# Two chunks of a feed-forward computed together in its first stage, slice by slice of the input

## The chip, the cores and the metric

The kernel runs as one program on 8 NeuronCores of one Trainium2 chip (two dies of four cores). Each core has its own inputs and outputs and the cores do not talk to each other. The time of a run is that of its slowest core, in device microseconds; a kernel's time is the median of its runs.

## The reference

One layer of an encoder is applied to 1024 frames of a prompt and to 32 frames of a running stream. Only the first feed-forward matters here; with x of 1024 columns and 2816 hidden units:

```python
def rms_norm(x, g):
    xf = x.astype(jnp.float32)
    y = xf * lax.rsqrt(jnp.mean(xf * xf, axis=-1, keepdims=True) + RMS_EPS)
    return (y * g.astype(jnp.float32)).astype(x.dtype)

def swiglu(x, w_gate, w_up, w_down):
    return (jax.nn.silu(x @ w_gate) * (x @ w_up)) @ w_down

h = x + 0.5 * rms_norm(swiglu(rms_norm(x, ff1_pre_g), ff1_w_gate, ff1_w_up, ff1_w_down), ff1_post_g)
```

After it come attention of two kinds, a second feed-forward and a last norm. All is float32.

## The kernel before

**The work of a core.** Each core computes the first feed-forward for 1024 frames, held as columns (`SLOTS`), with the model's 1024 rows in 8 slices of 128 (`KC`; `KH` = 4 of them are a row block). The 2816 hidden units are 22 chunks of 128 (`HIDDEN`). A float32 product is made of three products of TensorE (`split3`, L983): each operand is cut into a high part, made by ScalarE (`..._high`, `input_hi`), and a low part, what is left, made by VectorE (`..._low`, `input_lo`); high by high, high by low and low by high are added up in a bank of PSUM. Every operand so passes DMA, ScalarE, VectorE, TensorE.

**Blocks.** x is cut in blocks B11, B12 (slices 0 to 3; first and second half of the columns, `tile(0)`, `tile(1)`) and B21, B22 (slices 4 to 7). A chunk's gate weights are A11 (slices 0 to 3) and A12 (4 to 7), its up weights A21 and A22. From chunk 2 on (`FIRST`) a chunk is done in seven products instead of eight, by sums of operands: S1 to S4 of the weights, T1 to T4 of x. Each product is 4 slices by 3 = 12 matmuls of 128 x 128 by 128 x 512 (`product`, L990). It needs its weights (`op_ready`), its x blocks (`op_lo_x`) and a free bank: S2, S4 and S3 add on to a bank whose content ScalarE must have copied first, as the part g0, u1 or g1 of the chunk (`copied`).

**The first two chunks** need no sums, so they run while these are made: 8 x 2 x 2 x 3 = 96 matmuls each. `chunk_0` takes slice by slice, in each 6 for the gate and 6 for the up half, in banks 4 to 7; `chunk_1` follows in the same banks, each free when chunk 0's part is copied. The up half of chunk 1 has the norm's sums in its middle: `input_sums` (L1017) adds up the squares of x over its rows by a product with ones, float32, and lambda's sum of two columns. The root (`input_root`, L1602) and the gate's scaling (`first_gate`), silu and `first_hide` follow from it.

**Order.** Each engine's order is written out by hand, as one list per engine: `first_chunks` and `chunk_first` on ScalarE (L1707, L1762), the main list of VectorE (L2401) with its `chunk_first` (L2295), the loads of SyncE's queue (L858). Each engine takes its list strictly in order; an instruction that waits holds up all that is behind it. `chunk_first`, for chunk 2, is not touched by the change. On ScalarE it begins

```python
                c, n = FIRST, FIRST + 1
                copy_out(c, "u1")
                gate_silu(c, 0)
                op_high(n, "A11")
                op_high(n, "A12")
                copy_out(c, "g1")
```

and on VectorE with `gate_sum(c, 0)`, which the silu above waits for, and then `op_add(n, "S1")`. The last lines of VectorE's list ahead of it are the low parts of S3 and A22, `first_hide` of chunk 0 twice, the four low parts of T4 and `first_hide` of chunk 1 twice. SyncE loads chunk 3's weights in the order A22, A12, A11, A21 once A22 of chunk 2 has its low part (L753).

**Ahead of it all** TensorE does 16 rounds of small products with ones (`WARM_FIRST`): eight with a float32 product, eight with two fp32r products. They compute nothing that is used.

## Time and profile before

| | |
|---|---|
| time, median of 3 runs | 1069.04 us (1068.27 to 1070.42) |
| the profiled execution's own time | 1068.96 us |
| its span on the slowest core, core 0 | 1067.2 us |
| spans of the eight cores | 1063.8 to 1067.2 us |
| TensorE busy, core 0 | 1050.2 us |
| first product of chunk 2 starts, core 0 | 58.44 us |

Times within the execution are us from the start of the core's span. A line of a timeline gives start, duration, engine, line of the kernel, operation, what is written and read, shape, and in brackets how long the engine was idle before it and what ended that. Neighbours of one kind are drawn together (x4). A matmul's duration is longer than its distance from the next, since matmuls overlap; the pace is read from the starts.

### The profile page before, as it was taken

The numbers are of one execution on the slowest core, as the hardware profiler recorded it, in microseconds if no ns is written. First come the engines' busy times: TensorE is split into PE (matmuls) and PEld (weight loads), VectorE is DVE, ScalarE is ACT, GpSimd is POOL, SyncE is SP. The second block draws the span as 40 slices with busy tenths as digits, with TensorE's granted clock in tenths as the row PEclk, the third lists the DMA queues.
The fourth block names the chain that finished last, engine by engine and source line by source line (L and its number), as shares of the span: only waits on it lengthen the run. The fifth ranks groups of instructions, "written<-read, shape, count | busy, mean of one in ns | idle before, by whom it ended". The sixth has DMA issues, their size and how long they took to land.

```text
span 1067.2 us, 15455 instructions; the slowest of 8 cores (1063.8 to 1067.2 us)
## 1 busy us (share of the span) xinstructions
PE 1050.2 (98%) x5876; PEld 907.1 (85%) x5876; DVE 687.9 (64%) x1187; ACT 465.0 (44%) x814; POOL 7.5 (1%) x13
## 2 busy tenths in 40 slices
PE   8999999999999999999999999999999999999996
PEld 7788888888888888888888878988899888899996
DVE  5977687787878768745646698766656456551223
ACT  6863334333343343545656665544443343420011
POOL 0000000000000000000000000200000000000000
PEclk8999999999999999999999999999999999999998
DMA  8615165465556345899989871241220210999950
GB/s 253 224 69 184 63 217 178 149 206 173 192 168 199 127 139 178 220 292 290 223 243 223 220 187 41 70 134 47 90 67 9 77 48 4 303 330 324 326 186 21
DMA packets 67976, 178.62 MB, mean 167 GB/s; under 512 B 7872, under 2 KB 10048, under 8 KB 64960
## 3 DMA queue, kind: packets, MB, share of 16 engines
q1 hardware_dynamic: 67904, 177.64, 54.9%
q8 instruction: 47, 0.77, 0.3%
q14 instruction: 25, 0.20, 0.1%
HBM read 143.76 MB, written 33.85 MB: 166 GB/s over the span
## 4 chain that ended last, share of the span: by engine, by line
PE 95%; DVE 2%; DMA 1%; ACT 1%; issue 0%; SPq 0%; DVEq 0%
PE ps L984 20%; PE ps L985 20%; PE ps L986 20%; PE ps L1161 16%; PE ps L1320 7%; PE ps L1338 4%; PE ps L1134 2%; PE ps L1189 1%; PE ps L1300 1%; PE ps L1226 1%; DMA a_raw<-wu 1%; DMA x_f<-kept_a 1%; PE ps L1288 0%; PE ps L1255 0%; DVE ym L657 0%
## 5 line engine op out<-in xcount | busy, mean ns | idle before, releaser
L984 PE MATMUL ps<-operands_a,op_hi 128*128 128x512 f32 x352 | 137.8, 391 | 1.0 <-DVE operands_a L2105 0.5
L985 PE MATMUL ps<-operands_a,op_hi 128*128 128x512 f32 x352 | 137.5, 390 | 0.0
L986 PE MATMUL ps<-operands_a,op_lo 128*128 128x512 f32 x352 | 137.4, 390 | 0.0
L984 PE MATMUL ps<-ring_b_r,x 128*128 128x512 f32 x260 | 101.6, 391 | 1.0 <-ACT squares L1600 1.0
L986 PE MATMUL ps<-ring_b_r,x 128*128 128x512 f32 x260 | 101.2, 389 | 0.0
L985 PE MATMUL ps<-ring_b_r,x 128*128 128x512 f32 x260 | 101.2, 389 | 0.0
L1544 ACT ACTIVATE hidden<-ps 128x512 f32<-128x512 f32 x80 | 47.7, 597 | 117.7 <-PE ps L986 117.7
L984 PE MATMUL ps<-operands_b,op_hi 128*128 128x512 f32 x240 | 93.4, 389 | 0.0
L985 PE MATMUL ps<-operands_b,op_hi 128*128 128x512 f32 x240 | 93.4, 389 | 0.0
L986 PE MATMUL ps<-operands_b,op_lo 128*128 128x512 f32 x240 | 93.4, 389 | 0.0
L1161 PE MATMUL ps<-x,wh 128*128 128x512 f32 x256 | 80.2, 394 | 1.8 <-DVE values L2503 1.8
L1320 PE MATMUL ps<-ym,w 128*128 128x132 f32 x704 | 80.4, 277 | 0.4 <-DVE ym L2758 0.2
L1320 PEld LDWEIGHTS ps<-ym,w 128*128 128x128 f32 x704 | 79.6, 190 | 1.1 <-DVE ym L2758 0.8
L984 PEld LDWEIGHTS ps<-operands_a,op_hi 128*128 128x128 f32 x352 | 66.3, 188 | 15.6 <-DVE op_lo L2022 1.2
L1527 ACT ACTIVATE op_hi<-op_sum 128x512 fp32r<-128x512 f32 x80 | 49.3, 630 | 67.4 <-DVE op_sum L2044 67.3
L986 PEld LDWEIGHTS ps<-operands_a,op_lo 128*128 128x128 f32 x352 | 66.3, 188 | 13.8
L985 PEld LDWEIGHTS ps<-operands_a,op_hi 128*128 128x128 f32 x352 | 66.4, 189 | 13.7
L2133 DVE TENSOR_TENSOR ring_b_r<-ring_b,ring_b_r 128x512 fp32r<-128x512 f32 x65 | 44.8, 690 | 46.3 <-ACT ring_b_r L1595 46.2
L1161 PE MATMUL ps<-wh,x 128*128 128x256 f32 x384 | 70.3, 284 | 0.0
L2127 DVE TENSOR_TENSOR x<-x_f,x 128x512 fp32r<-128x512 f32 x77 | 52.7, 689 | 20.1 <-ACT x L1589 19.9
L1161 PEld LDWEIGHTS ps<-wh,x 128*128 128x128 f32 x384 | 59.7, 191 | 0.4 <-issue 0.4
L984 PEld LDWEIGHTS ps<-ring_b_r,x 128*128 128x128 f32 x260 | 48.8, 188 | 11.7 <-issue 1.6
(313 smaller groups left out, 2053.6 us busy)
## 6 DMA issues: line engine op xcount, KB each, us to landing
ring_b<-kept_b SPq DMA_DIRECT2D x65, 256.0 KB, 5.2
down_raw<-wd SPq DMA_DIRECT2D x22, 512.0 KB, 8.3
kept_b<-sums_t SPq DMA_DIRECT2D x11, 1024.0 KB, 5.8
kept_a<-sums_s SPq DMA_DIRECT2D x11, 1024.0 KB, 7.8
x_f<-kept_a SPq DMA_DIRECT2D x44, 256.0 KB, 5.7
w<-wg SPq DMA_DIRECT2D x22, 512.0 KB, 18.1
w<-wu SPq DMA_DIRECT2D x22, 512.0 KB, 18.5
w<-wd SPq DMA_DIRECT2D x22, 512.0 KB, 13.9
```

Source lines behind the costliest of these rows:

```text
L984: pe.matmul(out, wa, xa, start=start, stop=False, skip_group_check=True)
L985: pe.matmul(out, wa, xb, start=False, stop=False, skip_group_check=True)
L986: return pe.matmul(out, wb, xa, start=False, stop=stop, skip_group_check=True)
L1134: last = pe.matmul(v_bank(0, t), xa[:, k, t * P:(t + 1) * P], wa[:, 2:4, k, :], start=k == 0 and n == 0 and t % 2 == 0, stop=k == KC - 1 a ...
L1161: last = pe.matmul(out, lhsT, rhs, start=(k, n) == todo[0], stop=(k, n) == todo[-1])
L1189: last = pe.matmul(S, tri[:, which, :], part[:, s.slot, of * MQ2:(of + 1) * MQ2], start=start and part is sph, stop=False, skip_group_chec ...
L1320: last = pe.matmul(ps[:, gate_bank(c) + j, 0:MQ], w2[:, slot, k, :], ym[:, k, :], start=k == 0, stop=k == KC - 1)
L1338: last = pe.matmul(ps[:, DOWN_BANKS[d], 0:MQ], w2[:, slot, j, :], hid[:, c, :], start=c == 0, stop=c == HIDDEN - 1)
L1527: act.activation(op_hi[:, op_slot(op), :, :], op_fp32(c, op), ACT.Copy).then_inc(op_hi_ready, 1)
L1544: act.activation(h_part(c, part), ps[:, chunk_bank(c, PRODUCT[op][0]), :], ACT.Copy).then_inc(copied, 1)
L2127: dve.tensor_tensor(lo, raw_a, hi.bitcast(F32), ALU.subtract).then_inc(a_low, 1)
L2133: dve.tensor_tensor(lo, raw_b, hi.bitcast(F32), ALU.subtract).then_inc(b_low, 1)
```

## The change

The first row block of chunks 0 and 1 is computed together: for each of the slices 0 to 3, both halves of the columns, both chunks, gate and up, 24 matmuls, in all eight banks (`first_rows`, chunk 0 in banks 0 to 3 and chunk 1 in 4 to 7). The second row block follows chunk by chunk (`second_rows`). For this the weights of the first row block come in a new layout `w_first`, by slices: 128 rows of 4 x 128 (gate and up of chunk 0, gate and up of chunk 1); slice 0 is loaded in two pieces (0a for chunk 0, 0b for chunk 1). x's first half of slice 0 is now the first load, and pieces of one semaphore wait for the one before.

The norm's sums move from the middle of chunk 1's up half to behind the first product of chunk 2, into banks 2 and 3; lambda's sum goes alone ahead of chunk 1's last part, into bank 0. Chunk 2's products are in the order A11, S1, A12, S2, S4, S3, A22 instead of A11, A12, S1, S2, S4, S3, A22. On ScalarE the copies of chunk 1, the high parts of T3 and the copy of g0 of chunk 2 are now ahead of the root; on VectorE the low parts of T3 move behind those of chunk 2's first five operands. The loads of chunk 2's A11 and A21 go between the two halves of the eight loads of x's rows, and that of A12 of chunk 2 waits for one part less. Of the small products with ones the fp32r ones are 6 instead of 16.

```diff
-WARM_FIRST, WARM_NORM = 16, 7
-FIRST_SPLITS = [(0, "A11"), (0, "A21"), (0, "A12"), (0, "A22"), (1, "A11"), (1, "A12"), (1, "A21"), (1, "A22")]
-
-FIRST_PRODUCTS = 7
+WARM_FP32, WARM_FIRST, WARM_NORM = 8, 11, 7
+FIRST_SLOT = ["S2", "S4", "A11", "S3"]
+SLICES = {"0a": (0, slice(0, 2)), "0b": (0, slice(2, 4)), "1": (1, slice(0, 4)), "2": (2, slice(0, 4)), "3": (3, slice(0, 4))}
+FIRST_SPLITS = list(SLICES) + [(0, "A12"), (0, "A22"), (1, "A12"), (1, "A22")]
+SLICE_LOADS = {"0a": 16, "0b": 16, "1": 32, "2": 32, "3": 48}
+
+FIRST_PRODUCTS = 5
...
-FIRST_PROGRAM = ["A11", "A12", "S1", "S2", "S4", "S3", "A22"]
-SECOND_ORDER = ["A11", "S1", "S2", "S4", "A12", "S3", "A22"]
+FIRST_PROGRAM = ["A11", "S1", "A12", "S2", "S4", "S3", "A22"]
+SECOND_ORDER = ["A11", "S1", "A12", "S2", "S4", "S3", "A22"]
...
+SUM_BANKS = [BANK_Z - 4, BANK_V - 4]
...
+def first_bank(c, part):
+
+    return FIRST_BANK[part] - (0 if c else 4)
...
+            def load_slices(piece):
+                k, parts = SLICES[piece]
+                n = SLICE_LOADS[piece]
+                landed_in = {"0a": a11_in, "0b": a21_in, "1": a11_in, "2": a21_in, "3": a11_in}[piece]
+                if n > 16:
+                    sp.wait_ge(landed_in, n - 16)
+                sp.dma_start(slice_place(op_sum, piece).rearrange("p a c -> p (a c)"),
+                             w_first[k, :, parts.start * P:parts.stop * P]).then_inc(landed_in, 16)
...
-            load_a11(0)
+            sp.dma_start(x_raw[:, 0, tile(0)], xT[0, :, tile(0)]).then_inc(x_in[0], 16)
             sp.dma_start(gains[:], gains_d).then_inc(gains_in, 16)
-            sp.dma_start(x_raw[:, 0, tile(0)], xT[0, :, tile(0)]).then_inc(x_in[0], 16)
+            load_slices("0a")
+            load_slices("0b")
             sp.dma_start(x_raw[:, 0, tile(1)], xT[0, :, tile(1)]).then_inc(x0_second, 16)
-            load_a21(0)
-            sp.wait_ge(a11_in, 16)
-            load_x(1)
-            sp.wait_ge(x_in[0], 16)
-            for k in range(2, KH):
+            for k in range(1, KH):
+                load_slices(str(k))
                 load_x(k)
             load_second("A12", 0)
             load_second("A22", 0)
...
-            load_a11(1)
-            load_a21(1)
             load_second("A12", 1)
             load_second("A22", 1)
-            for b in range(NB):
+            for b in range(NB // 2):
                 load_rows(b)
             load_a11(2)
             load_a21(2)
+            for b in range(NB // 2, NB):
+                load_rows(b)
             load_second("A12", 2)
             load_second("A22", 2)
             load_down(0)
...
                 elif c == FIRST:
-                    pe.wait_ge(ln_done, 1)
-                    pe.wait_ge(lam_exp, 1)
+                    pe.wait_ge(copied, copy_n(0, "u1"))
+                    if op == "A11":
+                        pe.wait_ge(lam_exp, 1)
+                    elif op in ("A12", "A22"):
+                        pe.wait_ge(ln_done, 1)
...
+            def lam_sums():
+
+                pe.wait_ge(ones_ready, 1)
+                pe.wait_ge(copied, copy_n(0, "u1"))
+                pe.wait_ge(lam_prod, 1)
+                pe.matmul(ps[:, 0, 0:2], ones[0:HD, :], lamp[:], start=True, stop=True).then_inc(in_sums, 1)
...
             def input_sums():
 
-                pe.wait_ge(ones_ready, 1)
                 pe.wait_ge(diag_ready, 1)
                 for t in range(NT):
-                    pe.matmul(bank_pairs[0][:, t, :], ones[:], rstd[:, tile(t)], start=True, stop=True)
-                pe.wait_ge(lam_prod, 1)
-                pe.matmul(bank_pairs[1][:, 0, 0:2], ones[0:HD, :], lamp[:], start=True, stop=True).then_inc(in_sums, 1)
...
+                    last = pe.matmul(ps[:, SUM_BANKS[t], :], ones[:], rstd[:, tile(t)], start=True, stop=True)
+                last.then_inc(in_sums, 1)
...
+            def first_rows():
+
+                for k in range(KH):
+                    slot = op_slot(FIRST_SLOT[k])
+                    for t in range(NT):
                         pe.wait_ge(op_lo_x, X_SPLIT_N[f"B1{t + 1}", k])
-                    hi, lo = x_operand(f"B{row + 1}{t + 1}", k)
-                    last = split3(pe, ps[:, FIRST_BANK[f"{part}{t}"], :], hi_w[:, k, :], lo_w[:, k, :], hi, lo,
-                                  start=(row, k) == (0, 0), stop=(row, k) == (1, KH - 1))
-                return last
-
-            def chunk_0():
-                for k in range(KH):
-                    for part, op in (("g", "A11"), ("u", "A21")):
-                        if k == 0:
-                            pe.wait_ge(op_ready, first_n(0, op))
-                        last = first_slice(0, part, op, 0, k)
+                        for c in range(FIRST):
+                            if t == 0:
+                                pe.wait_ge(op_ready, first_n(("0a", "0b")[c] if k == 0 else str(k)))
+                            for j, part in enumerate("gu"):
+                                i = 2 * c + j
+                                last = first_products(c, part, t, 0, k, op_hi[:, slot, i, :], op_lo[:, slot, i, :])
                 last.then_inc(product_done, 1)
...
+            def second_rows():
+
+                for c in range(FIRST):
+                    for part, op in (("g", "A12"), ("u", "A22")):
+                        pe.wait_ge(op_ready, first_n((c, op)))
+                        if (c, part) == (1, "u"):
+                            lam_sums()
+                        hi_w, lo_w = first_parts(c, op)
                         for k in range(KH):
-                            last = first_slice(1, part, op, row, k)
+                            if (c, part) == (0, "g"):
+                                pe.wait_ge(op_lo_x, X_SPLIT_N["B22", k])
+                            for t in range(NT):
+                                last = first_products(c, part, t, 1, k, hi_w[:, k, :], lo_w[:, k, :])
                         last.then_inc(product_done, 1)
-                        if op == "A21":
-                            input_sums()
...
-                for w in ([ones] if n < WARM_FIRST // 2 else [ones_r, ones_r]):
+                for w in ([ones] if n < WARM_FP32 else [ones_r, ones_r]):
                     pe.matmul(ps[:, 3, 0:P], w[:], w[:], start=True, stop=True)
-            chunk_0()
-            chunk_1()
+            first_rows()
+            second_rows()
             for c in range(FIRST, HIDDEN):
                 for op in program(c):
                     product(c, op)
+                    if (c, op) == (FIRST, "A11"):
+                        input_sums()
...
             def first_chunks():
-                first_high(0, "A11")
                 act.wait_ge(gains_in, 16)
-                for j in range(KH):
+                input_hi("B11", 0)
+                slices_high("0a")
+                slices_high("0b")
+                input_hi("B12", 0)
+                slices_high("1")
+                for j in range(1, KH):
                     input_hi("B11", j)
                     input_hi("B12", j)
-                    if j:
-                        input_scale(j - 1)
-                    else:
-                        first_high(0, "A21")
+                    if j + 1 < KH:
+                        slices_high(str(j + 1))
+                    input_scale(j - 1)
                 first_high(0, "A12")
                 first_high(0, "A22")
                 input_scale(KH - 1)
...
-                for op in ("A11", "A12", "A21", "A22"):
+                for op in ("A12", "A22"):
                     first_high(1, op)
                 for j in range(KH):
                     input_hi("T1", j)
+                row_square(0)
+                row_square(1)
                 for part in FIRST_COPIES[:2]:
                     first_copy(0, part)
-                for n, block in enumerate(("T2", "T3", "T4")):
-                    row_square(2 * n)
-                    row_square(2 * n + 1)
-                    if n == 1:
-                        for part in FIRST_COPIES[2:]:
-                            first_copy(0, part)
-                    if n < 2:
-                        for j in range(KH):
-                            input_hi(block, j)
-                row_square(6)
-                row_square(7)
+                for j in range(KH):
+                    input_hi("T2", j)
+                row_square(2)
+                row_square(3)
+                for part in FIRST_COPIES[2:]:
+                    first_copy(0, part)
                 op_high(2, "A11")
+                for b in range(4, NB):
+                    row_square(b)
+                    if b == NB - 2:
+                        act.wait_ge(in_sums, 1)
+                        act.activation(lame[:], ps[:, 0, 0:2], ACT.Exp).then_inc(lam_exp, 1)
                 act.wait_ge(sq_ready, NB)
                 for part in FIRST_COPIES[:2]:
                     first_copy(1, part)
                 for op in SECOND_ORDER[1:5]:
                     op_high(2, op)
-                act.wait_ge(in_sums, 1)
-                act.activation(lame[:], bank_pairs[1][:, 0, 0:2], ACT.Exp).then_inc(lam_exp, 1)
+                for part in FIRST_COPIES[2:]:
+                    first_copy(1, part)
+                for j in range(KH):
+                    input_hi("T3", j)
+                copy_out(2, "g0")
                 input_root()
                 act.preload_act_table_set(SILU)
                 for t in range(NT):
                     gate_silu(0, t)
-                for part in FIRST_COPIES[2:]:
-                    first_copy(1, part)
                 op_high(2, "S3")
                 op_high(2, "A22")
                 for t in range(NT):
                     gate_silu(1, t)
-                copy_out(2, "g0")
                 for j in range(KH):
                     input_hi("T4", j)
...
-            first_low(0, "A11")
             dve.wait_ge(gains_in, 16)
-            for j in range(KH):
+            input_lo("B11", 0)
+            slices_low("0a")
+            slices_low("0b")
+            input_lo("B12", 0)
+            slices_low("1")
+            for j in range(1, KH):
                 input_lo("B11", j)
                 input_lo("B12", j)
-                if j:
-                    input_add("T1", j - 1)
-                else:
-                    first_low(0, "A21")
+                if j + 1 < KH:
+                    slices_low(str(j + 1))
+                input_add("T1", j - 1)
...
-            for block in ("T1", "T2", "T3"):
+            for block in ("T1", "T2"):
                 for j in range(KH):
                     input_lo(block, j)
+            op_low(2, "A11")
             for op in ("S1", "S2", "S4"):
                 op_add(2, op)
             row_diagonals()
-            for op in SECOND_ORDER[:5]:
+            for op in SECOND_ORDER[1:5]:
                 op_low(2, op)
+            for j in range(KH):
+                input_lo("T3", j)
             op_add(2, "S3")
...
+    first = [shared[n][c][:, :KH * P].reshape(P, KH, P) for c in range(FIRST) for n in ("wg1", "wu1")]
+    shared["w_first"] = np.stack(first, axis=2).transpose(1, 0, 2, 3).reshape(KH, P, 4 * P)
```

## Rows read from the trace of the kernel before

**Rows 1.** The page, busy time of each engine in us, share and count.

```profile
PE 1050.2 (98%) x5876; PEld 907.1 (85%) x5876; DVE 687.9 (64%) x1187; ACT 465.0 (44%) x814; POOL 7.5 (1%) x13
```

**Rows 2.** Cores: span and mean granted TensorE clock.

```profile
core 0: 1067.2 us, clock 0.994
...
core 6: 1063.8 us, clock 0.997
```

**Rows 3.** Timeline of TensorE, core 0: start us, us, instruction, idle before it.

```profile
4.57 2.73 PE L1347 MATMUL ps<-ones_r 128*128 128x128 f32 x16
7.78 0.47 PE L984 MATMUL ps<-operands_a,op_hi 128*128 128x512 f32 x1 [0.49 <-DVE operands_a L2105]
...
9.43 0.71 PE L984 MATMUL ps<-b,op_hi 128*128 128x512 f32 x1 [0.72 <-DVE b L2105]
...
11.48 0.79 PE L984 MATMUL ps<-operands_a,op_hi 128*128 128x512 f32 x1 [0.48 <-DVE op_lo L2022]
...
16.60 0.39 PE L984 MATMUL ps<-operands_a,op_hi 128*128 128x512 f32 x1
...
50.70 1.88 PE L1022 MATMUL ps<-rstd,ones 128*128 128x512 f32 x4
...
52.82 0.50 PE L984 MATMUL ps<-operands_a,op_hi 128*128 128x512 f32 x1
...
58.44 0.39 PE L984 MATMUL ps<-operands_a,op_hi 128*128 128x512 f32 x1
...
77.48 0.39 PE L984 MATMUL ps<-operands_a,op_hi 128*128 128x512 f32 x1
```

**Rows 4.** Windows, core 0: busy us of each engine, granted clock, DMA share, GB/s.

```profile
12.00:13.00 1.00, 1.00 (x4) 0.73 (x3) 0.08 (x1) 0.84 (x2) 0.00 (x0) 0.50 0.98 395
```

**Rows 5.** Timeline of ScalarE, core 0, the start.

```profile
6.05 0.72 ACT L1502 ACTIVATE operands_a<-x_raw,gains_sb 128x512 fp32r<-128x512 f32 x1 [1.85 <-DMA x_raw<-xT]
7.87 0.72 ACT L1502 ACTIVATE b<-x_raw,gains_sb 128x512 fp32r<-128x512 f32 x1 [1.10 <-DMA x_raw<-xT]
...
12.16 0.72 ACT L1502 ACTIVATE operands_a<-x_raw,gains_sb 128x512 fp32r<-128x512 f32 x1 [1.47 <-DMA x_raw<-xT]
```

**Rows 6.** Timeline of ScalarE, core 6, the start.

```profile
10.09 0.72 ACT L1502 ACTIVATE operands_a<-x_raw,gains_sb 128x512 fp32r<-128x512 f32 x1 [1.83 <-DMA x_raw<-xT]
```

**Rows 7.** Timeline of TensorE, core 6, the start.

```profile
21.29 0.47 PE L984 MATMUL ps<-operands_a,first_w 128*128 128x512 f32 x1 [1.15 <-DVE operands_a L2105]
```

**Rows 8.** Timeline of ScalarE, core 0, around chunk 2.

```profile
53.00 1.02 ACT L1604 ACTIVATE rstd<-ps 128x1024 f32<-128x1024 f32 x1
...
56.43 1.15 ACT L1611 ACTIVATE hidden<-hidden 128x512 f32<-128x512 f32 x2
...
59.61 0.63 ACT L1527 ACTIVATE op_hi<-op_sum 128x512 fp32r<-128x512 f32 x1
...
61.69 0.60 ACT L1544 ACTIVATE hidden<-ps 128x512 f32<-128x512 f32 x1
62.17 2.20 ACT L1495 ACTIVATE operands_b<-sums_b 128x512 fp32r<-128x512 f32 x4
66.86 0.60 ACT L1544 ACTIVATE hidden<-ps 128x512 f32<-128x512 f32 x1 [2.49 <-PE ps L986]
67.90 0.63 ACT L1611 ACTIVATE hidden<-hidden 128x512 f32<-128x512 f32 x1 [0.45 <-DVE hidden L2249]
69.43 0.63 ACT L1527 ACTIVATE op_hi<-a_raw 128x512 fp32r<-128x512 f32 x1 [0.89 <-DMA a_raw<-wg]
...
70.49 0.58 ACT L1544 ACTIVATE hidden<-ps 128x512 f32<-128x512 f32 x1
```

**Rows 9.** Timeline of VectorE, core 0, around chunk 2.

```profile
60.88 0.69 DVE L2076 TENSOR_TENSOR op_lo<-first_raw,op_hi 128x512 fp32r<-128x512 f32 x1
...
66.46 0.68 DVE L2247 TENSOR_TENSOR hidden<-ps,hidden 128x512 f32<-128x512 f32 x1
```

**Rows 10.** Timeline of SyncE's queue, core 0, chunk 3's first weights.

```profile
62.55 0.38 SPq L738 DMA_DIRECT2D a_raw<-wg  x1
```

More of the change, by code:

```diff
@@ L695, in first_parts, with slice_place @@
         def first_parts(c, op):
-            if c == 0 and op in ("A12", "A22"):
+            if c == 0:
                 return first_w[:, int(op == "A22"), 0, :, :], first_w[:, int(op == "A22"), 1, :, :]
-            slot = op_slot(({"A11": "S2", "A21": "S4"}, {"A11": "A11", "A12": "A12", "A21": "S3", "A22": "A22"})[c][op])
-            return op_hi[:, slot, :, :], op_lo[:, slot, :, :]
+            return op_hi[:, op_slot(op), :, :], op_lo[:, op_slot(op), :, :]
+        def slice_place(of, piece):
+            k, parts = SLICES[piece]
+            return of[:, op_slot(FIRST_SLOT[k]), parts, :]
         def first_fp32(c, op):
-            if op in ("A11", "A21"):
-                return a_raw[:, int(op == "A21"), :, :]
             return op_sum[:, op_slot(op), :, :] if c else first_raw[:, int(op == "A22"), 1, :, :]
@@ L1054, in chunk_1, with first_products @@
-            def chunk_1():
-                for part, ops in (("g", ("A11", "A12")), ("u", ("A21", "A22"))):
-                    for row, op in enumerate(ops):
-                        pe.wait_ge(op_ready, first_n(1, op))
+                    last = pe.matmul(ps[:, SUM_BANKS[t], :], ones[:], rstd[:, tile(t)], start=True, stop=True)
+                last.then_inc(in_sums, 1)
+            def first_products(c, part, t, row, k, hi_w, lo_w):
+                hi, lo = x_operand(f"B{row + 1}{t + 1}", k)
+                return split3(pe, ps[:, first_bank(c, f"{part}{t}"), :], hi_w, lo_w, hi, lo,
+                              start=(row, k) == (0, 0), stop=(row, k) == (1, KH - 1))
@@ L2415, in _ @@
                 input_lo("B22", j)
-            for op in ("A11", "A12", "A21", "A22"):
+            for op in ("A12", "A22"):
                 first_low(1, op)
```

72 lines of the change are left out of this document (32 added, 40 removed).

## The prediction

> **What bounds the kernel now.** The page of the profile first: TensorE is busy for 98% of the span [rows 1]. Time can then only be won where TensorE waits, runs at the lower clock, or does work that could go. The view by core comes next: the cores end within 3.4 us of each other, core 0 last and core 6 first [rows 2]. Then TensorE in order of time. On core 0 the first real product starts at 7.78 us, waits follow in the first slice, and the product at 11.48 waited for the low part of the up weights [rows 3]. From there twelve matmuls take 5.12 us, 0.427 each; from 16.60 to 50.70 there are 150 in 34.10 us, 0.227 each [rows 3]. The granted clock between is 0.50, so 1.2 against 2.4 GHz [rows 4]. The profiler's row gives 1.00 until the clock fell; the matmul's pace is the better witness. After 16.60 core 0 has no further TensorE wait in this stage.
>
> It is handy to state the start as one number, E: when full speed would have had to begin for what follows. On core 0, 168 matmuls are done at 50.70, so E = 50.70 − 168 × 0.227 = 12.6 us. ScalarE's rows tell why: its input is ready at 6.05 (slice 0, first half), 7.87 (second half) and 12.16 (slice 1) [rows 5], and chunk 0 alone has only 12 matmuls (2.7 us) per slice. Core 6 gets slice 1 at 10.09 [rows 6] but then loses 1.15 us before 21.29 [rows 7], waiting for the second row block of x, because chunk 0 is through the first one early. So the stage is bound by arrival of x, on every core.
>
> **What the change takes away.** With both chunks on each slice there are 24 matmuls, 5.4 us, per slice. Slice 1 need not be early: it must be there when slice 0 is through. The bytes ahead of slice 1 of x are equal in the two orders: two halves of x's slice 0, the gains, 512 KB of weights. From ScalarE's start on a half slice to TensorE's it takes 9.43 − 7.87 = 1.56 us [rows 3, 5]. Slice 1 is thus usable on core 0 at 12.16 + 1.56 = 13.7. By then slice 0 is through: its second half is usable at 7.87 + 1.56 = 9.4 and is 12 matmuls, ending at 12.2 at full pace. Left are 168 matmuls and the small lambda product: 13.7 + 38.1 + 0.3 = 52.1 for the first product of chunk 2, against 58.44 [rows 3]. Each later slice is 768 KB for 5.4 us of work, and 768 KB (the up weights and slice 1 of x) landed between 7.87 and 12.16, in 4.3 us, so no later slice is waited for. The wait of core 6 at 21.29 goes too, for the second row block is now wanted 10.9 us later.
>
> The clock. In the new order the same small waits stay (8.9 to 9.4, 12.2 to 13.7), and the warm-up is ten small matmuls shorter: six of the 16 that took 2.73 us from 4.57 are left, so it ends between 5.6 and 5.9, about when the first product can start (an estimate: piece 0a moves where x's first half was, which was there at 6.05, and is half its size). Below: 0. Above: all 24 matmuls of slice 0 at 0.427 from 6.2 on, ending at 16.5, 2.8 late. If the clock is low only in the first part, the 1.5 us ahead of slice 1 absorb it. I take 0.5, nearer the low end because half-speed work closes the very gaps that would hold the clock down: first product of chunk 2 at 52.6, a gain of 5.8.
>
> Arrival. The queue now issues slice 1 of the weights only when piece 0a has landed, ahead of x's slice 1. Below: x's slice 1 as early as on core 6, 2.1 earlier. Above: the queue runs dry for as long as one slice of x takes, 512 of the 768 KB in 4.3 us, 2.9 later. I take 0: what is queued by then (0b and x's second half, 384 KB) is worth 2.1 us at that rate.
>
> **What it adds after that.** Write b for the start of chunk 2's first product A11. A product is 12 matmuls, 2.72 us (77.48 − 58.44 is seven of them [rows 3]).
>
> *The sums*, 2.1 us with lambda [rows 3], are 1.8 without. They stood ahead of b and now stand behind A11: nothing won, +1.8 in the count from b. S1 covers the logarithm: that ends at b + 5.7, A12 wants it at b + 7.25. Without S1 between, it would cost 1.2.
>
> *ScalarE's tail.* Before, the logarithm began at 53.00, 5.4 us before b [rows 8]. Now it can begin only when the sums are there: b + 2.72 + 1.9 = b + 4.6. The order behind it is written out by hand and unchanged: logarithm, exponential and table load to the first silu, 56.43 − 53.00 = 3.43; two silus, two highs (S3, A22), two silus: 59.61 to 61.69 is 2.08 for four, so 3.1 for six; four highs of T4, 2.1; the copy of u1, 0.6 [rows 8]. So u1 is copied at b + 13.9. TensorE's S4 waits for that copy and wants it after A11, sums, S1, A12, S2: b + 12.7. Before, ScalarE sat idle 2.49 us ahead of the same copy [rows 8]. **A new wait of 1.3 us at S4.** One page of the Trainium skill bears on this, "ScalarE: Activation LUTs", section "What ACT_TABLE_LOAD costs": a switch of table costs 1.28 us plus about as much again for a drain, 2.66. The rows do not agree: exponential and load together end 3.43 us after the logarithm's start, which leaves no room for the drain, and it is the rows that are used. By the page S4 would wait 2.7 us and the result be 1.4 later.
>
> *What comes behind the copy.* S3 waits for the copy of g1, which on ScalarE stands behind silu(2,0) and two highs. silu(2,0) waits for VectorE's gate sum of chunk 2, behind the low of A22, two hides, four lows of T4, two hides: 60.88 to 66.46, then 1.4 to the silu at 67.90 [rows 8, 9]. A22's high now starts at b + 9.6, its low at b + 10.4, the silu at b + 17.3. Silu 0.53, two highs 1.06, copy 0.58 [rows 8]: g1 is there at b + 19.5. S4 ended at b + 14.0 + 2.7 = b + 16.7. **A second wait of 2.9 us at S3.** Before, g1 was copied at 71.07 and wanted at 72.0.
>
> *Chunk 3's load* hangs on A22's low as well: A11's was issued at 62.55 and used at 69.43 after a wait of 0.89 [rows 8, 10]. Now it leaves near b + 12.0. Below: 0, if it takes under 5.8 us. Above: 6.9 us again, landing 1.1 after the high wants it. I take 0.5, between.
>
> After that S3 and A22 run to b + 25.0. Chunk 3's A11 is wanted there, and its parts are ready near b + 21 (load at b + 18.9 at the latest, then the up weights' load, one sum, one low). The x rows 4 to 7 and A22 of chunk 2 are loaded later; the squares and S1's sum that want them run some 3 us ahead of need, and their price without that cover would be what the load is late. The A11 product's new waits (lambda, u1 of chunk 0) are met 5 and 9 us early.
>
> **The sum.** −5.8 (start) + 1.8 (sums behind b) + 1.3 (S4) + 2.9 (S3) + 0.5 (load) = +0.7 us. The profiled execution's own time is 1068.96 (span 1067.2, 1.8 around it), 0.1 under the median 1069.04: 1069.7 us.
>
> **Rivals.**
> 1. *No late chain.* The copies come in time, because VectorE and ScalarE catch up where I stack their rows end to end. Then 4.7 goes: 1065.0. It speaks for it that ScalarE is 44% busy; against it, each link of the chain depends on the one before and none has slack. It decides, as faster, once less than 1.9 of the 4.7 is left. 12%.
> 2. *Earlier arrival.* x's slice 1 lands like core 6's on all: 2.1 less, 1067.6, and with an undisturbed clock 1067.1; to be clearly faster it needs 2.9 less. 20%, half of it under the bound of 0.2%.
> 3. *Starved queue*, slower: the pieces wait for landings, run dry, and slice 1 is 2.9 later: 1072.6. It is clearly slower from 1.4 late. For: the loads of the start are late on every core, and pieces 0a and 0b are cut into rows of 1 KB, twice as many rows for the same bytes. 13%.
> 4. *The clock falls* between the slices or stays low from the shorter warm-up: 2.3 more, 1072.0. For: core 0's clock fell after waits of 0.49 and 0.72 us [rows 3, 4]; against: the waits left are 0.5 and 1.5 us between stretches of 2.7. The Trainium skill's "TensorE: Matmul & The Clock Gate", section "HAM oscillation — how this bites in real kernels", says that waits for the next slice bring back the low clock at every slice; by that rule the pace would be low again at slices 1 to 3. The trace agrees for the first slices only. 15%.
> 5. The forecast, 40%, itself within 1068.2 to 1071.2.
>
> Both waits and start gain are nearly equal and opposite, so within 0.2% (2.1 us, about what this kernel's measurement can tell from no change) gets the forecast and half of 2 and a little of 4: 52%; faster 22%, slower 26%. Range, down to rivals 2 and 1's upper part and up to 3: 1066.3 to 1072.6.
>
> **What would show it.** Right: first product of chunk 2 near 52.6 on the slowest core; S4 of chunk 2 waiting about 1.3 us on ScalarE's copy and S3 about 2.9; 0.427 pace in the first slices brief. Wrong: waits of TensorE on low parts of slice 1 to 3 (rival 3), a clock of 0.50 past 17 us (4), or S4 and S3 without a wait (1).

## The result and the profile after

The changed kernel takes 1071.05 us (median of 19 runs, lowest 1069.96) against 1069.04 before. The ratio is 1.0020, with an interval of 95% from 1.0013 to 1.0027. That is 2.0 us more: little, but the interval leaves out no change. All ratios here leave out the runs in which the cores of a die show a lower granted clock and take some per cent longer. The profiled execution took 1070.39 us, 1.4 more than the profiled one of before.

The cores of the changed kernel, span and granted clock, answer to [rows 2]:

```profile
core 0: 1068.3 us, clock 0.995
...
core 4: 1068.6 us, clock 0.995
...
core 6: 1067.8 us, clock 0.995
```

Core 4 is now last. Its TensorE in order of time answers to [rows 3] (start, us, instruction, idle before it). `split3` is now L1013 to L1015, the sums are L1060:

```profile
4.57 1.52 PE L1381 MATMUL ps<-ones_r 128*128 128x128 f32 x6
6.30 0.76 PE L1013 MATMUL ps<-operands_a,op_hi 128*128 128x512 f32 x1 [0.21 <-DVE op_lo L2059]
...
10.28 0.50 PE L1013 MATMUL ps<-operands_a,op_hi 128*128 128x512 f32 x1
...
13.81 0.39 PE L1013 MATMUL ps<-operands_a,op_hi 128*128 128x512 f32 x1
...
55.15 1.88 PE L1060 MATMUL ps<-rstd,ones 128*128 128x512 f32 x4
...
66.40 0.47 PE L1013 MATMUL ps<-operands_a,op_hi 128*128 128x512 f32 x1 [1.16 <-issue]
71.92 0.76 PE L1013 MATMUL ps<-operands_b,op_hi 128*128 128x512 f32 x1 [2.52 <-DVE op_lo L2120]
...
79.10 0.39 PE L1013 MATMUL ps<-operands_a,op_hi 128*128 128x512 f32 x1
```

The row at 13.81 is slice 1, and it has no wait. The row at 66.40 is the first matmul of S4, the one at 71.92 that of S3, and 79.10 is chunk 3's A11. The sums stand behind chunk 2's A11 of 12 matmuls, so that A11 starts at b = 55.15 − 2.72 = 52.43. From b to chunk 3 it takes 26.67 us; in the kernel before it was 19.04 [rows 3]. The 6.0 us won at the start are thus more than spent by the time chunk 3 starts, 27 us later.

The clock around S3, core 4, answers in kind to [rows 4] (window, its length, busy us of PE, PEld, DVE, ACT and POOL, granted clock, DMA share, GB/s). Below it stand the first rows of S3 on core 4, and S3's first row and chunk 3's on core 3, which waited as long and kept its clock:

```profile
70.00:72.00 2.00, 0.08 (x1) 0.11 (x1) 1.84 (x3) 2.00 (x5) 0.00 (x0) 0.98 0.71 287
72.00:74.00 2.00, 2.00 (x5) 1.63 (x6) 1.90 (x4) 0.98 (x2) 0.00 (x0) 0.50 0.00 0
...
76.00:78.00 2.00, 2.00 (x11) 1.61 (x10) 1.30 (x4) 1.38 (x3) 0.00 (x0) 1.00 0.00 0
```

```profile
72.48 0.63 PE L1014 MATMUL ps<-operands_b,op_hi 128*128 128x512 f32 x1
72.91 0.63 PE L1015 MATMUL ps<-operands_b,op_lo 128*128 128x512 f32 x1
```

```profile
71.54 0.47 PE L1013 MATMUL ps<-operands_b,op_hi 128*128 128x512 f32 x1 [2.55 <-DVE op_lo L2120]
...
77.10 0.39 PE L1013 MATMUL ps<-operands_a,op_hi 128*128 128x512 f32 x1
```

On core 4 TensorE stands still for most of 70 to 72, and behind that the clock is 0.50, which is 1.2 GHz: the matmuls start 0.43 us apart (72.48 and 72.91), not 0.227. The 24 matmuls of S3 and A22 take 79.10 − 71.92 = 7.18 us there and 77.10 − 71.54 = 5.56 us on core 3. So the fall costs 1.6 us.

ScalarE, core 4, answers to [rows 8]. L1565, L1577 copy parts of a chunk; L1637 begins the root; L1531, L1560 make high parts; L1644 is silu:

```profile
52.62 1.09 ACT L1565 ACTIVATE hidden<-ps 128x512 f32<-128x512 f32 x2 [1.26 <-PE ps L1015]
53.59 2.19 ACT L1531 ACTIVATE operands_b<-sums_b 128x512 fp32r<-128x512 f32 x4
...
57.07 1.03 ACT L1637 ACTIVATE rstd<-ps 128x1024 f32<-128x1024 f32 x1 [0.80 <-PE ps L1060]
...
59.20 1.28 ACT L1790 ACT_TABLE_LOAD   x1
60.49 1.16 ACT L1644 ACTIVATE hidden<-hidden 128x512 f32<-128x512 f32 x2
...
63.64 2.18 ACT L1531 ACTIVATE operands_b<-sums_b 128x512 fp32r<-128x512 f32 x4
65.72 0.58 ACT L1577 ACTIVATE hidden<-ps 128x512 f32<-128x512 f32 x1
69.67 0.63 ACT L1644 ACTIVATE hidden<-hidden 128x512 f32<-128x512 f32 x1 [3.38 <-DVE hidden L2293]
70.21 0.61 ACT L1560 ACTIVATE op_hi<-a_raw 128x512 fp32r<-128x512 f32 x1
70.73 0.61 ACT L1560 ACTIVATE op_hi<-second_raw 128x512 fp32r<-128x512 f32 x1
71.25 0.57 ACT L1577 ACTIVATE hidden<-ps 128x512 f32<-128x512 f32 x1
```

Read it backwards from S3. The bank that S3 wants is copied at 71.25. That copy stands behind two highs and silu(2,0), and the silu waited 3.38 us for VectorE. Ahead of it the copy of u1 runs at 65.72, and S4 started when it was done. Between 52.62 and 66.30 ScalarE is idle for 0.80 us only; before, it had 2.49 us to spare ahead of that copy [rows 8]. The trace puts S3's wait down to VectorE's low part (L2120), which was long made; the copy ends last.

VectorE, core 4, answers to [rows 9] (L2120 low of A22, L2283 hides, L2147 lows of T4, L2291 and L2293 chunk 2's gate sum):

```profile
62.81 0.69 DVE L2120 TENSOR_TENSOR op_lo<-first_raw,op_hi 128x512 fp32r<-128x512 f32 x1
63.41 1.29 DVE L2283 TENSOR_TENSOR hidden<-hidden 128x512 f32<-128x512 f32 x2
64.62 2.49 DVE L2147 TENSOR_TENSOR operands_b<-sums_b,operands_b 128x512 fp32r<-128x512 f32 x4
67.03 1.29 DVE L2283 TENSOR_TENSOR hidden<-hidden 128x512 f32<-128x512 f32 x2
68.23 0.69 DVE L2291 TENSOR_TENSOR hidden<-ps,hidden 128x512 f32<-128x512 f32 x1
```

SyncE issues chunk 3's A11 at 64.48 where it was 62.55 [rows 10]:

```profile
64.48 0.38 SPq L760 DMA_DIRECT2D a_raw<-wg  x1
```

Its high at 70.21 has no DMA wait any more (0.89 before [rows 8]).

Two things scatter over the cores and hide small effects. One is the start: the sums begin between 53.3 and 55.2 us. The other is a wait late in the first feed-forward, near 620 us, mostly for a square on ScalarE behind a late reload; it is in the kernel before too (0.96 us on its core 0) and differs from core to core and profile to profile. On core 6 of the changed kernel:

```profile
621.32 0.47 PE L1013 MATMUL ps<-ring_b_r,x 128*128 128x512 f32 x1 [1.70 <-ACT squares L1633]
```

So the comparisons below use two figures that leave both out. The **stretch** of a core is the time from the start of its sums to chunk 3's first product; on core 4 it is 79.10 − 55.15 = 23.95 us. The **tail** is the core's end, minus the start of the sums, minus the late wait (on core 7 of the changed kernel this is 1.34 us, put down to VectorE). Smallest and largest are over the eight cores of one profile:

| kernel | ratio to before (95%) | sums start, mean | stretch, smallest to largest | tail, mean | cores whose clock falls behind S3 |
|---|---|---|---|---|---|
| changed kernel | 1.0020 (1.0013 to 1.0027) | 54.6 | 22.3 to 24.0 | 1011.7 | 4 |
| u1_early | 1.0029 (1.0019 to 1.0040) | 54.8 | 23.8 to 25.4 | 1013.2 | 8 |
| g1_early | 0.9982 (0.9973 to 0.9992) | 54.5 | 19.5 | 1008.2 | 0 |
| both_early | 0.9972 (0.9961 to 0.9984) | 55.3 | 18.1 | 1007.1 | 0 |
| both_again | 0.9977 (0.9965 to 0.9988) | 54.8 | 18.1 | 1006.8 | 0 |
| filled_wait | 1.0010 (1.0001 to 1.0019) | 55.2 | 22.3 to 22.5 | 1011.2 | 0 |
| u1_filled | 1.0010 (1.0000 to 1.0021) | 55.4 | 22.5 | 1011.2 | 0 |
| warm_16 | 0.9974 (0.9964 to 0.9984) | 54.9 | 18.1 | 1007.1 | 0 |
| rows_back | 0.9976 (0.9967 to 0.9986) | 55.1 | 18.1 | 1006.7 | 0 |
| x_ahead | 0.9967 (0.9954 to 0.9980) | 54.7 | 18.1 | 1006.9 | 0 |
| x_ahead_warm | 0.9968 (0.9957 to 0.9979) | 55.0 | 18.1 | 1007.1 | 0 |

Sums_first has its sums in another place; its ratio is 1.0006 (0.9995 to 1.0016), and less the 2.72 us of the A11 that now follows the sums its stretch is 21.4 to 23.9 and its tail 1011.3, with the clock falling on 5 cores.

In the changed kernel itself the stretch is 22.3 us on three of the four cores without a fall (22.7 on core 1, which waits 2.87 us at S3), and 23.7 to 24.0 on the four with one: 1.4 to 1.6 us apart. The tails are 1010.6 to 1011.1 and 1012.3 to 1012.8.

### The profile page after: what moved, and what is told of

The parts are those of the page before. It is cut to its first block, busy times and chain, and to the rows that moved or that the text cites. A ratio compares the mean times of both kernels' runs of the same rounds, so it can differ in the third digit from the quotient of the medians.

```text
span 1068.6 us, 15439 instructions; the slowest of 8 cores (1065.0 to 1068.6 us)
## 1 busy us (share of the span) xinstructions
PE 1049.6 (98%) x5866; PEld 907.1 (85%) x5866; DVE 688.5 (64%) x1188; ACT 464.7 (43%) x815; POOL 7.5 (1%) x13
## 4 chain that ended last, share of the span: by engine, by line
PE 94%; DVE 2%; ACT 1%; DMA 1%; issue 1%; DVEq 0%; SPq 0%; ACTq 0%
PE ps L1013 20%; PE ps L1014 20%; PE ps L1015 20%; PE ps L1195 16%; PE ps L1354 7%; PE ps L1372 4%; PE ps L1168 2%; PE ps L1223 1%; PE ps L1334 1%; PE ps L1260 1%; DMA x_f<-kept_a 1%; PE ps L1322 0%; PE ps L1289 0%; DMA gains_sb<-gains 0%; DVE ym L677 0%
## 5 line engine op out<-in xcount | busy, mean ns | idle before, releaser
L1013 PE MATMUL ps<-operands_a,op_hi 128*128 128x512 f32 x352 | 138.6, 394 | 1.4 <-issue 1.2
L1015 PE MATMUL ps<-operands_a,op_lo 128*128 128x512 f32 x352 | 137.8, 391 | 0.0
L1013 PE MATMUL ps<-ring_b_r,x 128*128 128x512 f32 x260 | 101.7, 391 | 1.0 <-ACT squares L1633 1.0
L1015 PE MATMUL ps<-ring_b_r,x 128*128 128x512 f32 x260 | 101.3, 390 | 0.0
L1577 ACT ACTIVATE hidden<-ps 128x512 f32<-128x512 f32 x80 | 47.7, 596 | 115.5 <-PE ps L1015 115.5
L1013 PE MATMUL ps<-operands_b,op_hi 128*128 128x512 f32 x240 | 94.3, 393 | 2.5 <-DVE op_lo L2120 2.5
L1015 PE MATMUL ps<-operands_b,op_lo 128*128 128x512 f32 x240 | 93.9, 391 | 0.0
L1013 PEld LDWEIGHTS ps<-operands_a,op_hi 128*128 128x128 f32 x352 | 66.6, 189 | 15.8 <-issue 2.2
L1015 PEld LDWEIGHTS ps<-operands_a,op_lo 128*128 128x128 f32 x352 | 66.5, 189 | 14.0
L1560 ACT ACTIVATE op_hi<-op_sum 128x512 fp32r<-128x512 f32 x80 | 49.3, 629 | 66.7 <-DVE op_sum L2088 66.7
L1622 ACT ACTIVATE x<-x_f 128x512 fp32r<-128x512 f32 x77 | 48.0, 630 | 25.4 <-DMA x_f<-kept_a 15.6
```

The costliest lines, as they stand in the source:

```text
L1013: pe.matmul(out, wa, xa, start=start, stop=False, skip_group_check=True)
L1015: return pe.matmul(out, wb, xa, start=False, stop=stop, skip_group_check=True)
L1560: act.activation(op_hi[:, op_slot(op), :, :], op_fp32(c, op), ACT.Copy).then_inc(op_hi_ready, 1)
L1577: act.activation(h_part(c, part), ps[:, chunk_bank(c, PRODUCT[op][0]), :], ACT.Copy).then_inc(copied, 1)
L1622: act.activation(hi, raw_a, ACT.Copy).then_inc(a_high, 1)
```

## Experiments: the two waits

**u1_early.** The copy of u1 stands ahead of T4's four highs.

```diff
@@ first_chunks, ScalarE
                 for t in range(NT):
                     gate_silu(1, t)
+                copy_out(2, "u1")
                 for j in range(KH):
                     input_hi("T4", j)
@@ chunk_first, ScalarE
-                copy_out(c, "u1")
                 gate_silu(c, 0)
```

> The changed kernel with ScalarE's copy of u1 of chunk 2 taken ahead of the four high parts of T4. Theory (the two waits are one chain: S3 waits for g1, g1 for the silu, the silu for VectorE's gate sum, whatever S4 does): S4's wait of 1.2 us goes, S3's grows from 2.5 to about 3.8, the time stays at 1071.0 (ratio to before 1.002), or 0.3 more because the low clock comes on more cores. Rival (the waits are separate): S3's wait stays 2.5 and the time falls by 1.2 to 1069.8 (ratio 1.0008).

S4's wait is gone, and the whole of it and a little more stands at S3 (4.12 to 4.47 us; VectorE's lows of T4, which wait for the highs that the copy now stands ahead of, start 0.15 later). On core 7 (TensorE, then the windows):

```profile
71.72 0.77 PE L1013 MATMUL ps<-operands_b,op_hi 128*128 128x512 f32 x1 [4.21 <-issue]
```

```profile
70.00:72.00 2.00, 0.28 (x1) 0.30 (x2) 1.35 (x3) 2.00 (x5) 0.00 (x0) 0.75 0.37 151
72.00:74.00 2.00, 2.00 (x6) 1.52 (x5) 1.90 (x4) 0.77 (x2) 0.00 (x0) 0.50 0.01 2
74.00:76.00 2.00, 2.00 (x6) 1.62 (x5) 1.97 (x4) 0.72 (x2) 0.00 (x0) 0.50 0.00 0
76.00:78.00 2.00, 2.00 (x6) 1.52 (x6) 1.77 (x3) 1.19 (x3) 0.00 (x0) 0.54 0.00 0
```

The low clock now holds to 76 us and beyond, and it comes on every core. Making one of two waits for the same late engine vanish won nothing. The rest became one longer gap and the clock paid for it: the stretch is 23.8 to 25.4 us in place of 22.3 to 24.0. The ratio, 1.0029, is above the changed kernel's, but their intervals overlap.

**g1_early.** The copy of g1 stands right behind that of u1, and VectorE's gate sum of chunk 2, which the silu waits for, goes ahead of the hides.

```diff
@@ chunk_first, ScalarE
                 copy_out(c, "u1")
+                copy_out(c, "g1")
                 gate_silu(c, 0)
                 op_high(n, "A11")
                 op_high(n, "A12")
-                copy_out(c, "g1")
@@ VectorE's list
             op_low(2, "A22")
+            gate_sum(2, 0)
             for t in range(NT):
                 first_hide(0, t)
@@ chunk_first, VectorE
-                gate_sum(c, 0)
```

> The changed kernel with the gate sum of chunk 2 ahead of chunk 0's hides on VectorE and the copy of g1 directly behind that of u1 on ScalarE. Theory: S3's wait goes (g1 is copied about 0.6 us after u1, while S4 runs for 2.7), and with it the low clock behind it; S4's wait of 1.2 stays. 2.5 to 2.8 for the wait and 1.6 for the clock less: 1066.8 (ratio 0.998). Rival (chunk 3's loads or operands are what TensorE would wait for next): at most half of it, 1069 (ratio 1.000), with a wait at chunk 3's first product.

ScalarE and TensorE of core 0:

```profile
65.61 1.05 ACT L1577 ACTIVATE hidden<-ps 128x512 f32<-128x512 f32 x2
66.56 0.62 ACT L1644 ACTIVATE hidden<-hidden 128x512 f32<-128x512 f32 x1
69.46 0.63 ACT L1560 ACTIVATE op_hi<-a_raw 128x512 fp32r<-128x512 f32 x1 [2.28 <-DMA a_raw<-wg]
```

```profile
66.28 0.47 PE L1013 MATMUL ps<-operands_a,op_hi 128*128 128x512 f32 x1 [1.16 <-issue]
```

S4 waits as before, S3 not at all, and the clock stays up on all cores. The high of chunk 3's A11 now waits 2.28 us for its load and TensorE does not notice. The ratio falls by 0.0038, 4.1 us. The stretch is 19.5 us on every core: 2.8 less than on the cores of the changed kernel that kept their clock, and 4.4 less than on those that lost it. So S3's wait cost 2.8 us, 0.3 more than the idle time in the trace, and the fall of the clock 1.6.

**both_early** has both edits.

> Both moves together. Theory: no wait of TensorE between the first slice and chunk 3, so the whole gain of the start is left less nothing: 1071.05 - 1.2 - 2.6 - 1.6 = 1065.6 (ratio 0.9968). Rival (a part of the 5.8 us of the start is handed back by other things further on, since cores that end last also wait in the down stage): 1067.5 or more (ratio 0.9985), with the same starts of chunk 3 as the theory has.

No wait is left between the sums and chunk 3. The stretch is 18.1 us on every core, 1.4 less than in g1_early, which is the cost of S4's wait, and the tail is 4.6 us shorter than the changed kernel's (1007.1 against 1011.7). This version beats both kernels: 0.9972, and 0.9977 in a second set of runs. That lies between the theory's 0.9968 and the rival's 0.9985, and the rival is right in part: some is handed back at the wait near 620 us. It is 0.3 us on average over the cores of the kernel before, 0.9 in both_early and 0.5 in both_again. On core 4 of both_early it is 2.27 us, and the clock is 0.50 behind it too (620 to 622 us).

## Experiments: the clock behind a wait

**filled_wait.** The wait stays and TensorE works in it, on a bank that nothing reads any more; the output is unchanged.

```diff
@@ product
+                if (c, op) == (FIRST, "S3"):
+                    for n in range(10):
+                        pe.matmul(ps[:, BANK_X, :], ones_r[:], x_operand("B11", 0)[0], start=True, stop=True)
                 pe.wait_ge(op_ready, low_n(c, op))
```

> The changed kernel with ten products of 128x512 with ones, of no use, ahead of S3 of chunk 2, where TensorE waits 2.5 us: 2.3 us of work in the wait, nothing else moved. Theory (1.6 us of the result are the clock that the wait brings down): no 0.50 clock behind S3 on any core, S3 starts when it did, and the slowest cores gain 1.6 to 1.7: 1069.4 (ratio 1.0003). Rival (the slow products behind the wait come from something else, such as VectorE's or the loads' traffic, or the wait is the whole price): no change, 1071.0 (ratio 1.002).

Core 0, TensorE and one window:

```profile
68.60 2.50 PE L1023 MATMUL ps<-operands_a,ones_r 128*128 128x512 f32 x10
71.28 0.47 PE L1013 MATMUL ps<-operands_b,op_hi 128*128 128x512 f32 x1 [0.18 <-issue]
```

```profile
72.00:74.00 2.00, 2.00 (x10) 1.62 (x10) 1.90 (x4) 0.64 (x1) 0.00 (x0) 1.00 0.00 0
```

No core loses its clock behind S3, and the stretch is 22.3 to 22.5 us on all eight, which in the changed kernel only cores without a fall had. The ratio, 1.0010, lies between theory and rival, and its interval overlaps the changed kernel's. Only four cores had the fall, and a kernel's time is that of its slowest core, which in this profile is one that started late (core 3, sums at 56.96) or lost its clock elsewhere (core 7, near 622 us).

**u1_filled** puts fourteen such products in the longer wait of u1_early, where every core had the fall.

> u1_early with fourteen products of ones by x (128x512 each, 3.2 us, into bank 4, which nothing reads any more) set on TensorE ahead of chunk 2's S3, where u1_early waits 4.1 us and the clock then falls on all eight cores. The output is as before. If the low clock behind the wait is a price of its own (1.7 us where it holds for 3.4 us, 3.4 where it holds for 6.8), the start of chunk 3 comes earlier by that on every core: 1.7 to 3.4 us less than u1_early, ratio 0.9997 to 1.0013. Rival: the wait is what costs and the clock only shows it: 1.0029 again, or more if the products of ones run into the wait's end.

```profile
67.39 3.43 PE L1023 MATMUL ps<-operands_a,ones_r 128*128 128x512 f32 x14
71.67 0.47 PE L1013 MATMUL ps<-operands_b,op_hi 128*128 128x512 f32 x1 [0.85 <-DVE op_lo L2123]
```

```profile
74.00:76.00 2.00, 2.00 (x10) 1.65 (x10) 1.97 (x4) 1.30 (x3) 0.00 (x0) 1.00 0.00 0
```

(Both of core 2.) The stretch goes from 23.8 to 25.4 us to 22.5 on every core, and the ratio from 1.0029 to 1.0010, 2.0 us. The copy comes no earlier, S3 starts no earlier, and the kernel is faster. The low clock is a price of its own, which was the theory.

## Experiments: did the moved sums make the tail late?

**sums_first.**

```diff
@@ TensorE
+            input_sums()
             for c in range(FIRST, HIDDEN):
                 for op in program(c):
                     product(c, op)
-                    if (c, op) == (FIRST, "A11"):
-                        input_sums()
@@ first_chunks, ScalarE
-                copy_out(2, "g0")
                 input_root()
                 act.preload_act_table_set(SILU)
+                copy_out(2, "g0")
```

> The changed kernel with one part taken back: the norm's sums stand ahead of chunk 2's A11 again, and on ScalarE the root and the table load stand ahead of the copy of g0. My theory now is that the tail is late because ScalarE has work without a gap from the copies of chunk 1's up half at 52.6 us to the copy of u1 at 65.7, with only 0.8 us idle ahead of the logarithm (after, core 4). Taking the sums forward then wins these 0.8 us and no more: u1 copied at b + 13.1, S4 waits about 0.4, S3 about 2.5 again, its low clock stays: -0.8 us against the changed kernel, ratio 1.001 to 1.0015. The rival is the working of my prediction, which hung the chain on the sums: logarithm 2.7 us earlier, all behind it too, both waits together 1.0 in place of 3.7 and no fall of the clock: -4.4 us, ratio 0.998.

Core 7 has its sums at 52.42, so they start just where core 4 of the changed kernel starts A11:

```profile
64.81 0.58 ACT L1576 ACTIVATE hidden<-ps 128x512 f32<-128x512 f32 x1
68.76 0.63 ACT L1643 ACTIVATE hidden<-hidden 128x512 f32<-128x512 f32 x1 [3.37 <-DVE hidden L2292]
69.93 0.63 ACT L1559 ACTIVATE op_hi<-a_raw 128x512 fp32r<-128x512 f32 x1 [0.54 <-DMA a_raw<-wg]
```

```profile
65.49 0.47 PE L1013 MATMUL ps<-operands_a,op_hi 128*128 128x512 f32 x1 [0.27 <-issue]
71.67 0.60 PE L1013 MATMUL ps<-operands_b,op_hi 128*128 128x512 f32 x1 [3.17 <-issue]
```

The copy of u1 comes 65.72 − 64.81 = 0.9 us earlier and S4's wait shrinks to 0.27, but S3's grows to 3.17 and its first matmul is only 0.25 earlier. On this core a third thing ends last in between: the load of chunk 3's A11, ahead of the copy of g1 in ScalarE's list, 0.54 late. Cores 3 and 7 alone have that (waits of 3.43 and 3.17); on the six others S3 waits 2.44 to 2.62. On the three cores with neither a late load nor a fall behind S3 the stretch, less A11, is 21.4 us against 22.3: 0.9 less, the theory's 0.8. The ratio, 1.0006, is 1.5 us under the changed kernel's and far from the rival's 4.4 (0.998). So the place of the sums has a small part in the late chain. The main part is ScalarE's own list: about 13 us of work from the end of chunk 1 to the copy of u1. TensorE reaches that point 6 us sooner than before, and ScalarE, which had idled there, no longer can.

## Experiments: the start

These are tried on both_early, where no wait behind hides what they do. **warm_16** has the warm-up of the kernel before.

```diff
-WARM_FP32, WARM_FIRST, WARM_NORM = 8, 11, 7
+WARM_FP32, WARM_FIRST, WARM_NORM = 8, 16, 7
```

> both_early with the warm-up of the kernel before: 16 instead of 6 small matmuls behind the 8 in fp32. In the profiles of the changed kernel and its variants about one core in four runs its first nine matmuls of slice 0 at 0.427 us in place of 0.227, which is 2.0 us, and the sums then start near 55 us. Theory 1: the short warm-up causes that; with 16 no core shows the pace of 0.427 in slice 0, the first product starts at 7.5 instead of 6.3, and slice 0 ends at 13.0 to 13.4, when slice 1 is usable: the sums of the slowest core stay at 54.5 to 55.2, ratio 0.997 as both_early. Theory 2 (arrival rules, and the waits inside slice 0 bring the low clock whatever went ahead): the low pace shows on some cores later in slice 0, as in the kernel before, and the result is 1 to 2 us above both_early, 0.998 to 0.999.

The low pace is nearly gone: one core shows it, for four matmuls (at 8.02 us). With the short warm-up 14 of 64 cores (the changed kernel and the seven variants with it so far) ran six to nine matmuls of slice 0 at the 0.427 pace. The time is the same, 0.9974, and the sums start at 54.9 on average as without it. The first product comes later (6.4 to 8.0 us instead of 5.7 to 7.4), which would cost what the clock gives; the two are not told apart here.

A low pace further on is another matter. On four cores of the variants (core 6 of both_early, core 3 of filled_wait, core 5 of sums_first, core 0 of u1_filled) TensorE waited 2.05 to 2.30 us within slice 0 or ahead of slice 1, the clock was 0.50 behind it, and their sums are the last of their profiles. Core 7 of u1_filled waited 2.35 us at slice 1 and kept its clock.

**rows_back** loads the x rows 4 to 7 ahead of chunk 2's weights again.

> both_early with the load order of the x rows taken back: rows 4 to 7 are loaded ahead of chunk 2's gate and up weights, as in the kernel before. The prediction costed this move at nothing, since squares and diagonals run ahead of need. Theory: no effect either way, 0.997 as both_early, within 0.5 us. Rival: chunk 2's first weights are then 2 us later, ScalarE's high of A11 stands in front of the squares, and all of ScalarE's work of the tail shifts: up to 2 us slower, 0.999.

0.9976, mean tail 1006.7: no effect, as the prediction costed it.

**x_ahead** takes slice 1 of x out from behind a landing wait; **x_ahead_warm** adds the long warm-up; **both_again** stands beside them.

```diff
@@ SyncE's queue
-            for k in range(1, KH):
+            load_x(1)
+            load_slices("1")
+            for k in range(2, KH):
                 load_slices(str(k))
                 load_x(k)
```

> both_early with slice 1 of x loaded ahead of slice 1 of the weights, so that SyncE issues it near 3.0 us, right behind x's second half of slice 0, and does not first wait for the landing of weight piece 0a (in the profiles so far it goes out at 5.0 to 5.7 us). Theory: the queue runs short there (the DMA engines are 75 to 85% busy from 2 to 6 us), so slice 1 of x lands 1 to 2 us earlier, TensorE's waits at slice 1 (0.3 to 2.3 us, on about half of the cores) go, and the sums start at 53.0 to 54.5 instead of 54.8 to 57.5 on cores without the low pace in slice 0: 0.5 to 1.5 us, ratio 0.9955 to 0.997. Rival, that the bytes set it whatever their order: the weights of slice 1 then land later by what x gains, or piece 0b and x's second half land later since they share the engines with more bytes; the same waits stand in another place and the ratio stays 0.997 to 0.998.

> x_ahead with the warm-up of 16 small matmuls in place of 6 (as in warm_16). Theory: the low pace in slice 0 (14 of 64 cores with the short warm-up, 1 of 8 with the long one) goes, at the price of a first product at 6.5 to 7.3; if slice 1 is early, that later first product is no longer hidden: sums at 54.0 to 55.0 on all cores, ratio 0.996 to 0.997, and with less spread over the cores than x_ahead. Rival: no difference from both_early, 0.997 to 0.998.

> both_early once more, beside the two others on the same chip: 0.9972 again, 0.9965 to 0.998.

SyncE's issue of slice 1 of x, core 0, in both_again and then in x_ahead, and below it what x_ahead's ScalarE waits for instead:

```profile
5.47 0.43 SPq L858 DMA_DIRECT2D x_raw<-xT  x1
```

```profile
3.07 0.43 SPq L858 DMA_DIRECT2D x_raw<-xT  x1
```

```profile
7.68 0.42 ACT L1545 ACTIVATE op_hi<-op_sum 128x256 fp32r<-128x256 f32 x1 [2.54 <-DMA op_sum<-w_first]
```

The load leaves 2.4 us earlier and TensorE's waits at slice 1 nearly go (at most 0.26 us, on two cores; 0.6 and 0.8 on two in both_again). But on core 0 piece 0b, usable at 7.68 instead of 6.02, and x's second half are 1.6 us later and the weights of slice 1 1.9 us (11.36, not 9.44), and the sums start at 54.7 on average against 54.8. The ratios, 0.9967 and 0.9977, differ by less than their intervals. That is the rival's picture: the same bytes in another order move the wait and win nothing that can be told. 0.9967 is the best figure of the study, and it is not told apart from both_early.

## Why the prediction was right or wrong

The time lies in the range, 1.35 us above the forecast of 1069.7. That it is so near is in part luck: the forecast lacks a cost of 1.6 us, and has 0.5 us for a load that cost nothing and 0.2 too little gain at the start. At chunk 3's first product, core 4 after against core 0 before [rows 3], the terms read (the costs of the two waits and of the clock are the differences of the stretches above):

| step | predicted | measured |
|---|---|---|
| start: first product of chunk 2 | −5.8 (at 52.6) | −6.0 (at 52.43) |
| sums behind it | +1.8 | +1.8 |
| S4 waits for the copy of u1 | +1.3 | +1.4, of which 1.2 idle |
| S3 waits for the copy of g1 | +2.9 | +2.8, of which 2.5 idle |
| chunk 3's load | +0.5 | 0 |
| clock behind S3's wait | none | +1.6 |
| sum | +0.7 | +1.6 (79.10 − 77.48) |

**The start** came out within 0.2 us. Slice 1 was ready on ScalarE at 11.4 and not 12.2 on core 4, but slice 0 ran slowly at first (nine matmuls from 6.30 to 10.28), so slice 1 started at 13.81 without a wait. That is the mixture of early arrival and low clock that I costed at 0 and 0.5. From 10.28 on the pace is 0.227 through slices 1 to 3. By the Trainium skill's "TensorE: Matmul & The Clock Gate", section "HAM oscillation — how this bites in real kernels", the low pace returns at every slice where TensorE waits for the next one. The changed kernel's trace does not show that: core 4 does not wait there, and core 3, which waits 1.22 us ahead of slice 1, keeps the pace of 0.227 too. In the changed kernel rival 4 happened in slice 0 alone. Rivals 2 and 3 did not.

**The late chain** was met link by link: u1 copied at b + 13.9 (65.72 + 0.58 − 52.43) as predicted, silu(2,0) at b + 17.2 (17.3), g1 copied at b + 19.4 (19.5). The table load took 1.28 us and the silu began 1.29 after it, so the rows were the right price. The Trainium skill's "ScalarE: Activation LUTs", section "What ACT_TABLE_LOAD costs", has 2.66 us for it with the drain, and the measurement decides. What I had less well is why it was late. I hung it on the sums; sums_first shows that they account for 0.9 us of it, and the trace has ScalarE at work without a gap for the rest. The wait at S3 hung on an order alone: with g1 copied ahead of the silu it is gone (g1_early).

**The load** was in its bounds, at the low end: the silu ahead of it is itself late, which covers the load. When the silu comes early (g1_early) it waits 2.28 us, hidden.

**The step that failed** is the term S3, "a second wait of 2.9 us". It was costed as a wait and nothing else. I looked for the clock's fall only at the start, in rival 4, and none of the terms had the clock for the one place where my own working put TensorE to rest for nearly 3 us. That is 1.6 us on the slowest core, more than the whole error at chunk 3's start (0.9). The fall is shown by filled_wait and u1_filled to be a cost apart from the wait, and it is why g1_early wins 4.1 us and not 2.8.

What stays open: why cores with the same wait differ. Core 3 (2.55 us) and core 1 (2.87) kept the clock, core 4 (2.52) lost it. Also open is what makes the late reload near 620 us late, which sets the slowest core of several variants.

## What to carry to other kernels

Time won at the head of one engine is kept only as far as the engines that feed its next stage have slack at that point: look for their last idle time before believing the gain. Cost a predicted TensorE wait with its clock as well; one wait of 2.5 us cost 1.4 to 1.6 us more where the clock fell behind it, and taking away one of two waits for the same late engine can merge them into one that brings the clock down on more cores. In a list in strict order, put ahead the small copies that another engine waits for, even if the work they pass is also due.

## What the hardware showed

- Waits of nearly one length (2.52 to 2.87 us) brought TensorE to 1.2 GHz on some cores and not on others; a wait of 4.1 to 4.5 us (u1_early) did so on all eight, on four of them for longer (6.8 us against 3.4). Filling the wait with products that nothing reads kept the clock up on all eight (filled_wait, u1_filled).
- On core 4 nine matmuls of slice 0 ran at about 0.427 us, while the granted clock of the window from 8 to 10 us stands as 1.00: at the start of a run the pace of the matmuls is the better witness of the clock.
- A wait costs more than its idle time in the trace even at full clock: S3's 2.5 us of idle time cost 2.8 us of the stretch, S4's 1.2 cost 1.4 (18.1, 19.5 and 22.3 us). Part of it is the matmul ahead of the wait, which takes its whole 0.39 us where the pace is 0.227.
